# Experts by halves: values of one half gathered beside keys of the other

## What was changed

The 128 picks of a tile are split into two halves of four heads. Each half has its own gates, gelu, coefficients, transposed indices and coefficients. A buffer of values holds 64 picks of two tokens in place of 128 picks of one, so there are as many gathers and matmuls as before. The values of a half are issued beside the keys of the next half (of the same tile, or in a latent stage of the next tile), one by one in turn; six or eight steps of keys, of two rows each, stand between a half's coefficients and its first value. Picking for tile 2 moves beside those pairs. In a latent stage the values no longer wait in the plan for the queries of tile 2.

```diff
@@ -212,6 +212,9 @@
 STEP = 2
 STEPS = PICKS // STEP
 ENDS = 4
+H_STEPS = STEPS // 2
+AHEAD = (6, 8)
+PICKS_FROM = 9
 LEAD = 48 // STEP
...
@@ -349,26 +352,48 @@
 def expert_segments(s):
+
     c, ts = [], tiles(s)
-    for i in range(STEPS):
-        c += [("u", s, ts[0], i)]
-        c += {STEPS // 2 + 4: [("g", s, ts[0], 0)], STEPS // 2 + 8: [("g", s, ts[0], 1)]}.get(i, [])
+
+    def beside(values, keys, extras):
+        for i, (v, u) in enumerate(zip(values, keys)):
+            c.extend([v, u] + extras.get(i, []))
+
+    def u(t, a, b):
+        return [("u", s, t, i) for i in range(a, b)]
+
+    def v(t, a, b):
+        return [("v", s, t, i) for i in range(a, b)]
+
+    for i in range(H_STEPS):
+        c += [("u", s, ts[0], i)] + {8: [("g", s, ts[0], 0)], 12: [("g", s, ts[0], 1)]}.get(i, [])
     for t in ts:
-        c += [("c", s, t, i) for i in range(3)]
-        if t + 1 in ts:
-            some = pick_segments(s, t + 1) + [("g", s, t + 1, 0)]
-            for i in range(LEAD):
-                c += [("v", s, t, i)] + some[len(some) * i // LEAD:len(some) * (i + 1) // LEAD]
-            for i in range(STEPS - LEAD):
-                c += [("u", s, t + 1, i), ("v", s, t, LEAD + i)]
-                c += [("g", s, t + 1, 1)] if i == 4 else []
-            c += [("f", s, t, 0)]
-            for i in range(STEPS - LEAD, STEPS):
-                c += [("u", s, t + 1, i)]
-                c += {STEPS - LEAD + 1: [("f", s, t, 1)], STEPS - LEAD + 4: [("f", s, t, 2)],
-                      STEPS - LEAD + 7: [("f", s, t, 3)]}.get(i, [])
+        n = AHEAD[t == 2]
+        at = [H_STEPS, H_STEPS + n // 2, H_STEPS + n]
+        if t == 2:
+            c += [("f", s, 1, 0)]
+        c += [("c", s, t, 0)] + u(t, at[0], at[1])
+        if t == 2:
+            c += [("f", s, 1, 1)]
+        c += [("c", s, t, 1), ("c", s, t, 2)] + u(t, at[1], at[2])
+        extras = {4: [("g", s, t, 2)], 8: [("g", s, t, 3)]}
+        if t == 1:
+            for k in range(HALF_PICK):
+                extras[PICKS_FROM + 3 * k] = [("pick", s, 2, k)]
+        if t == 2:
+            extras[2] = [("f", s, 1, 2)]
+            extras[6] = [("f", s, 1, 3)]
+        m = H_STEPS - n
+        beside(v(t, 0, m), u(t, at[2], STEPS), extras)
+        k = n // 3
+        c += [("c", s, t, 3)] + v(t, m, m + k) + [("c", s, t, 4), ("c", s, t, 5)] + v(t, m + k, H_STEPS)
+        if t == 1:
+            extras = {0: [("g", s, 2, 0)], 4: [("g", s, 2, 1)]}
+            for k in range(HALF_PICK, PICK_STEPS):
+                extras[6 + 2 * (k - HALF_PICK)] = [("pick", s, 2, k)]
+            beside(v(t, H_STEPS, STEPS), u(2, 0, H_STEPS), extras)
         else:
-            c += [("v", s, t, i) for i in range(STEPS)] + [("f", s, t, i) for i in range(ENDS)]
+            c += v(t, H_STEPS, STEPS) + [("f", s, t, i) for i in range(ENDS)]
     return c
...
@@ -396,18 +421,16 @@
     return c
-def gathers(s):
-
-    out, ts = [], tiles(s)
-    out += [("u", s, ts[0], k) for k in range(PICKS)]
-    for t in ts:
-        if t + 1 in ts:
-            out += [("v", s, t, i) for i in range(STEP * LEAD)]
-            for k in range(PICKS - STEP * LEAD):
-                out += [("u", s, t + 1, k), ("v", s, t, STEP * LEAD + k)]
-            out += [("u", s, t + 1, k) for k in range(PICKS - STEP * LEAD, PICKS)]
-        else:
-            out += [("v", s, t, i) for i in range(PICKS)]
+def gathers():
+
+
+
+    some = [seg for seg in all_expert_segments() if seg[0] in ("u", "v")]
+    out, i = [], 0
+    while i < len(some):
+        both = some[i:i + 2] if len({x[0] for x in some[i:i + 2]}) == 2 else some[i:i + 1]
+        out += [(x[0], x[1], x[2], STEP * x[3] + k) for k in range(STEP) for x in both]
+        i += len(both)
     return out
...
@@ -419,8 +442,9 @@
         t0 = tiles(s)[0]
         out["pick", s, t0, 0] = [("q", s, t0, 3)]
         out["u", s, t0, 0] = [("pick", s, t0, HALF_PICK - 1)]
-        out["u", s, t0, STEPS // 2] = [("pick", s, t0, last_step)]
-        out["v", s, t0, 0] = [("q", s, tiles(s)[-1], 3)]
+        out["u", s, t0, H_STEPS] = [("pick", s, t0, last_step)]
+        if s % 2:
+            out["pick", s, 2, 0] = [("q", s, 2, 3)]
         if s % 2:
             out['u', s - 1, 0, 12] = [('prep', s)]
             out["A", s, 0] = [("u", s - 1, 0, 16)]
...
@@ -431,8 +455,8 @@
         if s:
             last = tiles(s - 1)[-1]
             out["out", s, 0, t0] = [("pick", s - 1, last, last_step)]
-            out["head", s, t0] = [("c", s - 1, tiles(s - 1)[0], 0)]
-            out["pick", s, t0, 0] += [("c", s - 1, last, 2), ("g", s - 1, last, 1), ("pick", s - 1, last, last_step)]
+            out["head", s, t0] = [("c", s - 1, tiles(s - 1)[0], 3)]
+            out["pick", s, t0, 0] += [("c", s - 1, last, 5), ("g", s - 1, last, 3), ("pick", s - 1, last, last_step)]
     return out
...
@@ -481,9 +505,11 @@
 ARENA = 16424
-def v_token(i):
-
-    return 32 * (i % 4) + i // 4
+def v_pair(i):
+
+
+    q = i % (PICKS // 2)
+    return 16 * (q % 4) + q // 4
 def chain(program):
...
@@ -1409,25 +1450,41 @@
                 if p % BATCH == 0:
                     pe.wait_ge(sem("spread_ready"), BATCHES * n + b + 1)
                 r = wait_row(pe, "v", s, t, p)
-                g, c = v_token(p) // 32, v_token(p) % 32
+                g, c = v_pair(p) // 16, 2 * (v_pair(p) % 16)
                 w0 = 32 * BATCH * (b % 2) + 32 * (p % BATCH) + 31 - c
+                half = 2 * p // PICKS
                 for hf in range(2):
                     at = 32 * ((g + 2 * hf) % 4)
                     last = pe.matmul(bank[EXPERT_BANKS[hf]][at:at + 32, :], spread_w[:, w0:w0 + 32],
-                                     r[:, hf * 512:(hf + 1) * 512], start=c == 0, stop=c == 31)
+                                     r[:, hf * 512:(hf + 1) * 512], start=c == 0 and half == 0,
+                                     stop=c == 30 and half == 1)
                 row_used(last, "v", s, t, p)
             def experts(s):
                 ts, l = tiles(s), layer(s)
                 def begin_sums(t):
-                    yield "c", s, t, 1
-                    pe.wait_ge(sem("coef_ready"), n_of(l, t) + 1)
-                    transposes(("coefT", s, t), [coef])
-                    for hf in range(2):
-                        begin("vsum", s, t, hf)
-
-                def end_sums(t):
+                    n = n_of(l, t)
+                    for half in range(2):
+                        yield "c", s, t, 3 * half + 1
+                        pe.wait_ge(sem("coef_ready"), 2 * n + half + 1)
+                        out = begin("coefT", s, t, half)
+                        done(paired(out, act2[:, n % 2, 64 * half:64 * half + 64]), "coefT", s, t, half)
+                        if half == 0:
+                            for hf in range(2):
+                                begin("vsum", s, t, hf)
+
+                def sums(t):
+                    for i in range(STEPS):
+                        yield "v", s, t, i
+                        for p in range(STEP * i, STEP * i + STEP):
+                            expert_sums(s, t, p)
+
+                yield from in_turn(*(part(t) for part in (sums, begin_sums, lambda t: index_rows(s, t)) for t in ts))
+
+            def ends(s):
+                l = layer(s)
+                for t in tiles(s):
                     yield "f", s, t, 1
                     pe.wait_ge(sem("half_out"), n_of(l, t) + 1)
                     out = begin("turn", s, t)
...
@@ -1832,36 +1878,45 @@
                         for p in range(end - 4, end):
                             wait_used(act, "v", stage_of(nb // TILES, nb % TILES), nb % TILES, p)
                     else:
-                        act.wait_ge(sem("spread_zeroed"), 1)
+                        act.wait_ge(sem("spread_zeroed"), 2)
                     at, c = 32 * BATCH * (b % 2) + 31, BATCH // 4
-                    dst = spread_w[:, at:at + 32 * (BATCH - 1) + 1:32].rearrange("p (c g) -> p g c", g=4)
-                    src = coefT.rearrange("p (g c) -> p g c", g=4)[:, :, c * b:c * b + c]
+                    half, k = b // (BATCHES // 2), b % (BATCHES // 2)
+                    dst = spread_w[:, at:at + 32 * BATCH].rearrange("p (c g w) -> p g c w", c=c, g=4)[:, :, :, 0:2]
+                    src = coefT[:, half].rearrange("p (g c) j -> p g c j", g=4)[:, :, c * k:c * k + c, :]
                     act.copy(dst, src).then_inc(sem("spread_ready"), 1)
                 def coefficients(t):
                     n = n_of(l, t)
-                    yield "c", s, t, 0
-                    act.wait_ge(sem("dots_ready"), n + 1)
-                    step(act.activation(act2[:, n % 2], act2[:, n % 2], ACT.Gelu))
-                    act.sem_inc(sem("gelu_ready"), 1)
-                    yield "c", s, t, 2
-                    if n:
-                        act.wait_ge(sem("spread_ready"), BATCHES * n)
-                    copy_out(("coefT", s, t), coefT, P)
-                    spread(t, 0)
```

(162 more changed lines are left out.)

15 lines of the change are left out of this document (7 added, 8 removed).

## The computation

```python
def peer_ffn(h, wq, keys, u, v):          # h: N x 1024
    q = (x @ wq).reshape(N, PEER_HEADS, 2, PEER_QDIM // 2)
    s = jnp.einsum('nhpd,hpkd->nhpk', q, keys)
    s1, i1 = lax.top_k(s[:, :, 0], PEER_TOPK)
    s2, i2 = lax.top_k(s[:, :, 1], PEER_TOPK)
    cand = (s1[..., :, None] + s2[..., None, :]).reshape(N, PEER_HEADS, -1)
    best, pos = lax.top_k(cand, PEER_TOPK)
    ...
    experts = (e1 * PEER_NKEYS + e2).reshape(N, 128)
    gate = jax.nn.softmax(best, axis=-1).reshape(N, 128)
    a = jax.nn.gelu(jnp.einsum('nkd,nd->nk', u[experts], x))
    return jnp.einsum('nk,nkd->nd', gate * a, v[experts])

def trunk_layer(x, mod, lp, layer_idx, ctx):
    ...
    y = merge_branches((ya, yb, yc, yd), gates, lp['w_branch'], lp['w_out'])
    x = layer_norm(ALPHA * x + g1 * y, ...)
    h2 = x * (1.0 + sc2) + sh2
    f = peer_ffn(h2, ...)
    return layer_norm(ALPHA * x + g2 * f, ...)
```

## The kernel as it stood

| | before |
|---|---|
| time, median of 3 runs | 3334.26 us (3327.35 to 3344.17) |
| profiled execution, its own time | 3318.69 us |
| its span | 3316.9 us |
| PE / DVE / POOL / ACT busy | 77% / 55% / 50% / 15% |
| bytes moved by DMA | 1187.84 MB, mean 358 GB/s |
| of them by the gathers' queue | 805.40 MB, 1536 gathers |
| granted TensorE clock, mean | 0.855 |

### Its profile

One profiled execution on the slowest core, in us unless ns is written; L12 is line 12 of the kernel. 1 busy time (PEld: TensorE's weight loads), 2 busy tenths in 40 slices (PEclk: granted clock), 3 DMA queues, 4 the chain that ended last, 5 costly groups with the idle time before them and its releaser, 6 DMA issues.

```text
span 3316.9 us, 40103 instructions
## 1 busy us (share of the span) xinstructions
PE 2564.6 (77%) x14508; PEld 1608.8 (49%) x14508; DVE 1823.9 (55%) x4672; ACT 484.8 (15%) x1282; POOL 1655.9 (50%) x1540
## 2 busy tenths in 40 slices
PE   7998789699997887877653879879998742776287
PEld 6797557468666766733000128656866540000011
DVE  1332878834267667563469238864318788645701
ACT  2421222321100122110000001232110010000000
POOL 0000247541444454245777765753244477777775
PEclk8899889899998888987767989989999776756599
DMA  9866899888999998899999988978899999999997
GB/s 359 297 236 230 347 415 385 322 318 326 403 386 370 370 415 314 314 358 385 408 361 391 409 330 330 401 286 343 345 397 374 367 374 376 409 409 407 339 409 310
DMA packets 280560, 1187.84 MB, mean 358 GB/s; under 512 B 33144, under 2 KB 36248, under 8 KB 235308
## 3 DMA queue, kind: packets, MB, share of 16 engines
q0 software_dynamic: 221184, 805.40, 62.7%
q1 hardware_dynamic: 51576, 369.79, 28.4%
q10 hardware_dynamic: 7604, 10.08, 0.9%
HBM read 1181.18 MB, written 3.94 MB: 357 GB/s over the span
## 4 chain that ended last, share of the span: by engine, by line
PE 32%; POOL 24%; DVE 20%; DMA 11%; issue 10%; ACT 2%; ACTq 1%; DVEq 0%; SPq 0%; POOLq 0%
POOL rows L2501 24%; PE bank L1101 7%; DMA rows<-in_peer_u,picked 6%; DVE rows L2431 6%; PE bank L1078 5%; PE bank L1374 4%; DMA rows<-in_peer_v,picked 4%; PE bank L1104 4%; PE bank L1416 3%; PE bank L1348 3%; PE bank L1025 1%; PE bank L1067 1%; PE bank L1381 1%; DVE arena L2028 1%; PE bank L1035 1%
## 5 line engine op out<-in xcount | busy, mean ns | idle before, releaser
L2501 POOL DMA_INDIRECT rows<-in_peer_u,picked x768 | 910.1, 1185 | 942.3 <-DVE picked L2431 364.3
L2431 DVE CUSTOM_DVE_ANT_0 rows<-rows,h 128x1024 f32<-128x1024 f32 x768 | 921.3, 1224 | 490.8 <-DMA rows<-in_peer_u,picked 474.4
L2501 POOL DMA_INDIRECT rows<-in_peer_v,picked x768 | 745.6, 971 | 691.0 <-PE bank L1416 474.3
L1416 PE MATMUL bank<-rows,spread 128*32 128x512 f32 x3072 | 778.4, 687 | 248.0 <-DMA rows<-in_peer_v,picked 229.4
L1416 PEld LDWEIGHTS bank<-rows,spread 128*32 128x32 f32 x3072 | 106.1, 114 | 836.9 <-DMA rows<-in_peer_v,picked 699.5
L1078 PE MATMUL bank<-ring,hT 128*128 128x256 f32 x1920 | 470.2, 405 | 20.4 <-ACTq L1691 11.5
L1078 PEld LDWEIGHTS bank<-ring,hT 128*128 128x128 f32 x1920 | 387.4, 206 | 83.2 <-issue 16.0
L1101 PE MATMUL bank<-hT,ring 128*128 128x128 f32 x2944 | 375.6, 282 | 17.0 <-DMA ring<-in_blocks 8.8
L1101 PEld LDWEIGHTS bank<-hT,ring 128*128 128x128 f32 x2944 | 354.4, 197 | 68.4 <-issue 66.5
L2064 DVE TENSOR_TENSOR arena<-bank,arena 128x128 f32<-128x128 f32 x192 | 55.8, 290 | 334.7 <-ACT arena L1570 328.5
L1476 ACT COPY arena<-bank 128x256 f32<-128x256 f32 (+2 forms) x326 | 129.3, 397 | 640.3 <-PE bank L1078 245.5
(11 more groups left out here) (251 smaller groups left out, 2221.1 us busy)
## 6 DMA issues: line engine op xcount, KB each, us to landing
ring<-in_blocks SPq DMA_DIRECT2D x326, 1024.0 KB, 8.5
rows<-in_blocks SPq DMA_DIRECT2D x22, 1024.0 KB, 7.6
rows<-in_peer_u,picked POOLq DMA_INDIRECT x768, 7.5
rows<-in_peer_v,picked POOLq DMA_INDIRECT x768, 7.3
arena<-in_keys ACTq DMA_DIRECT2D x4, 1024.0 KB, 10.6
out<-x SPq DMA_DIRECT2D x3, 512.0 KB, 5.9
states<-in_states ACTq DMA_DIRECT2D x2, 520.0 KB, 7.4
x<-in_x_sample SPq DMA_DIRECT2D x1, 1024.0 KB, 20.1
```

Source lines behind the costliest of these rows:

```text
L1416: last = pe.matmul(bank[EXPERT_BANKS[hf]][at:at + 32, :], spread_w[:, w0:w0 + 32], r[:, hf * 512:(hf + 1) * 512], start=c == 0, stop=c == 31)
L2431: row_used(v.tensor_tensor_reduce(out=r, in0=r, in1=h2[:, local(t), :], scale=1.0, scalar=0.0, op0=ALU.mult, op1=ALU.add, accum_out=act2[: ...
L2501: g.indirect_dma_start(row[m % ROWS], None, flat[kind], bass.IndirectOffsetOnAxis(ap=at, axis=0))\
```

## Forecast, written ahead of the run

The prediction took the DMA engines (fixed bytes) and TensorE (attention work) to bound the kernel in turn. Its terms summed as 3334 - 25 - 12 - 24 = 3273 us, with a range of 3195 to 3345.

## Measured

New time over old: 1.0142, so slower.

The changed kernel took 3385.11 us (median of 4, 3377.58 to 3395.69) against 3334.99 us for the kernel before. The ratio is 1.0142, 95% interval 1.0113 to 1.0170. Its profiled execution has a span of 3375.6 us, 58.7 us more than the 3316.9 us of before.

What follows compares the result with a forecast made beforehand.

Steps and rivals of the forecast that it cites:

- the sum: Whole kernel: 3334 us less 25 (tail of layer 1), 12 (tail of layer 0) and 24 (attention, both layers), giving 3273 us.
- The premise: Whole kernel: with gathers and matmuls unchanged, gain must come from stretches where DMA engines or TensorE stood idle; no size.
- the case for the other side: Gathers and attention: strict order and picking beside pairs delay work, 20 us per layer, 3375 us; slower by over 0.5%: 0.14.
- The tail of layer 1: After layer 1's attention work: mixing halves wins about 25 of 63 us (677 us for some 480 gathers, 614 would do).
- Keys alone: After the attention work: keys alone move 377 GB/s with VectorE at 54.88 of 60 us; keys and values in turn, 409.
- The tail of layer 0: End of layer 0, after its attention work: gains perhaps 12 us, less because its pace is nearer to full already.
- Exchanging some 64 values for keys: Under the attention: moving some 64 values, about 1 us of TensorE each, relieves full TensorE by about 12 us per layer.

## Afterwards

### Why the prediction was wrong

The forecast was 3273 us, faster, with a range from 3195 to 3345. The kernel took 3385.11 us, 1.4% slower.

**The main cause is the place of tile 2's picking, and the step that failed is that the sum gave its move no cost.** Each of its ten picks in a layer is some 5.5 us of VectorE work. They ran beside values, which VectorE has no part in; the change put them between dots of keys. With that picking left out, the changed kernel took 3329.82 us in place of 3385.11; left out of the kernel before, it changed 3333.11 us to 3331.55, which is nothing. So some 55 us of VectorE work in each latent stage (its busy time in the changed kernel is 1829.8 us with these picks and 1720.0 without, in two stages) were free as long as they ran beside values alone, and cost some 55 us in sum over the two stages once they ran between dots of keys. In the 208 buffers of layer 1 around these picks the cost is 30.9 us, and GpSimd, which issues the gathers, shows it in two parts: it waited 19.6 us for late dots to free a buffer, and its issues took 12.3 us longer (216.5 against 204.2 us), because an issue that begins inside a dot is held up by it. With each pick cut in three the kernel took 3354.21 us; with 40 values of tile 1 alone again in each latent stage and the picks beside them, 3353.75.

**The premise: no gather and no matmul goes away, only the neighbours of the work change.** Right, but it was applied to one side only. The prediction counted which idle time the pairs would fill, and did not count that the picks, which had used the idle VectorE of the values alone, now shared it with dots. Only the case for the other side named picking beside the pairs.

**The tail of layer 1 gains 25 us from mixing keys and values by halves.** The mechanism was right: pairs without a pick moved 409 GB/s, against 377 for keys alone. The size was off. Between the two kernels without these picks, the time from the last query matmul of layer 1 to the end fell from 629.8 to 619.6 us, so 10 us and not 25. Most of the 15 us lost at the turn to tile 2's coefficients stayed: the 64 gathers from the 1345th on took 97.3 us in the kernel before, 96.7 in the changed one and 94.2 in the changed one without the picks, where 82 is the pace. Keys alone and the final normalization of tile 1, on VectorE beside keys, stand there in all three; no run tells them apart.

**Keys alone leave the DMA engines short, at 377 GB/s, with VectorE busy 54.88 of 60 us.** The rate was right, but GpSimd did not wait for VectorE there. GpSimd's line in the kernel before, 2690 to 2770 us, keys alone:

```profile
L2501 POOL DMA_INDIRECT rows<-in_peer_u,picked x59 | 64.1, 1086 | 18.0 <-issue 18.0
```

GpSimd waited for no dot, and its 64.1 us of issues with 18.0 us between them fill the 80 us (instructions at the edges are counted whole), while VectorE waited 8 times for keys that had not landed. An issue took 1.09 us on average, where an undisturbed one takes 0.94. So the pace of keys alone was that of GpSimd, whose issues get longer beside dots; the prediction looked at VectorE's load and left out the engine that issues the gathers.

**The tail of layer 0 gains 12 us.** Not there. The 769th gather, the first after that tail, was issued at 1970.5 us in place of 1941.3. Without the picks it was issued at 1948.3 in the changed kernel and at 1942.3 in the kernel before, so even then halves won nothing up to there.

**Exchanging some 64 values for keys relieves the attention by 12 us in each layer.** This step failed. Between 720 and 840 us TensorE's busy time fell from 117.2 to 113.8 us, with 888 matmuls in place of 938. The matmuls of values fell from 96 to 72, which is 2.8 us (12.4 to 9.6) and not 12. And the attention work was no further for it: the 512th matmul that merges the branches began at 822.8 us, where it had begun at 823.2. A TensorE that is busy 58 of 60 us was read as the limit of the attention's pace. What holds that pace was not isolated by a run. In layer 1, without the picks, the attention even ends later with halves. The last query matmul, without the picks in the kernel before and then in the changed one:

```profile
L1374 PE MATMUL bank<-hT,ring x256: 274/275/421, 2659.7 to 2693.9; 128*128 128x128 f32 x128
```

```profile
L1407 PE MATMUL bank<-hT,ring x256: 274/275/422, 2668.1 to 2703.8; 128*128 128x128 f32 x128
```

That is 9.9 us later, of which 6.0 were there before layer 1 began, and it takes back the 10 us that the tail wins. So halves by themselves come out even. These are single executions: the kernel before, with and without picks that cost it nothing, is 4.2 us apart at this point (2689.7 and 2693.9).

**The way to the other side: strict order of the gathers and picking beside the pairs, 20 us in each layer, 3375 us.** The outcome came true, the mechanism in part. Strict order was named, but as a value held up by a full TensorE that holds up the key behind it; the picking was named as something that makes the stages start later. What was measured is a late dot, behind a pick, that holds up the keys and values behind it, and an issue that a dot makes longer, which was not named at all. The chance of 0.14 was too low. The price of 20 us in each layer was near: 50 in sum were measured. A buffer of keys and one of values take 2.56 us at full pace (2 times 1.28), a dot takes 1.31 of that, and a pick of about 5.5 us has to fit in what is left of several pairs. The changed kernel lost some 3 us for each pick: 30.9 us for ten picks in layer 1.

### What to carry to other kernels

Before work is interleaved more evenly, ask which small tasks lived in the idle time that goes away, and price each in its new place: a task of 5 us between the consumers of an in-order ring of eight buffers costs some 3 us of transfer time, even while the engine's average load stays at 41 to 48 of 60 us. A change of this kind is tested well by leaving the suspected task out of both kernels: here it was 55 us in one and nothing that can be measured in the other. Cutting the task in pieces removed the waits of the ring (19.6 us in the 208 buffers of layer 1), but not its effect on the engine that feeds the ring, whose issues took 227.9 us there against 204.2 without the task.

### What the hardware showed that was not expected

GpSimd's own pace is almost the limit of the gathers. An undisturbed issue takes 0.94 us with 0.30 us between two, so 1.24 us for a buffer that the DMA engines move in 1.28. Only 0.04 us is spare, so a longer issue is hardly made up: in the 208 buffers of layer 1, with the picks cut in three, issues took 23.7 us more than without picks, and the stretch 24.5 us more.

An issue gets longer when it begins while VectorE runs a dot or another operation with two inputs of 128x1024 or so. After gather number 1088, in the trace with the picks cut in three, 185 issues began inside a dot, and 48% of them took over 1.1 us (mean of all 1.25). Of the 9 that began inside a MAX8 and the 216 that began with VectorE idle, none did. What tells the two halves apart is how much of the dot was left. With 0.30 us or more left, an issue took that rest and 0.81 us more, within 0.02 us, in all cases but one, which began 0.02 us after its dot and took 0.94. With less left, 0.94 to 1.10 us covered it. A dot that begins inside an issue is not held up: it took 1.23 us, as any other. In steady pairs the two engines fall in step: the issue of values begins just before the dot, the issue of keys as it ends, and issues take 0.94 and 1.01 us. Anything on VectorE that moves the dots breaks the step. This is read from traces, and no run here isolates what it costs from the other effects of a pick. The Trainium skill, "SBUF — State Buffer", section "SBUF: two separate sides", has a port pair that VectorE and GpSimd share under an exclusive lock, held for the whole instruction, by a VectorE operation with two SBUF inputs against a GpSimd operation that reads SBUF. The issue of 1.94 us that began 0.10 us into a dot of 1.23 us agrees with it, if an issue, which takes its 128 indices from SBUF, counts as such an operation; no run here shows that the lock is the reason.
